# The experts' weight blocks, each requested as two transfers of 1 MB instead of one of 2 MB

**Trace summary.** How to read it: one execution, slowest core, us unless ns; L and a number is a source line. 1 busy time by engine, 2 the same in 40 slices (tenths; PEclk the granted TensorE clock), 3 DMA queues, 4 the chain that set the end, 5 groups by cost and what they waited for, 6 DMA issues and landing times.

```text
span 1766.6 us, 18969 instructions
## 1 busy us (share of the span) xinstructions
PE 1639.8 (93%) x7244; PEld 889.5 (50%) x7244; DVE 730.5 (41%) x1324; ACT 284.6 (16%) x623; POOL 25.1 (1%) x30
## 2 busy tenths in 40 slices
PE   5999999999989898898998988998999999999998
PEld 3467786433333242332332423332776878888743
DVE  3785432333313223233242232332134653777755
ACT  3123440301010010100100101000243334010000
POOL 0110000000000000000000000000000000000000
PEclk9999999999999999999999999999999999999999
DMA  9895235899999999999999999999533323344440
GB/s 380 300 345 148 95 111 227 317 431 429 430 430 431 428 431 429 430 431 429 431 428 430 429 430 431 429 430 415 205 101 138 137 103 143 143 170 164 150 183 24
DMA packets 85535, 537.21 MB, mean 304 GB/s; under 512 B 6080, under 2 KB 7488, under 8 KB 59872
## 3 DMA queue, kind: packets, MB, share of 16 engines
q1 hardware_dynamic: 81664, 530.60, 74.1%
q10 hardware_dynamic: 3808, 5.78, 0.9%
HBM read 535.31 MB, written 1.05 MB: 304 GB/s over the span
## 4 chain that ended last, share of the span: by engine, by line
PE 67%; DMA 27%; DVE 4%; DVEq 1%; ACT 1%; issue 1%; POOL 0%; ACTq 0%; SPq 0%
PE ps L1924 22%; PE ps L2299 20%; DMA ring<-in_w_up 12%; DMA ring<-in_w_gate 10%; PE ps L2641 6%; PE ps L2829 5%; DMA ring<-in_w_down 4%; PE ps L2279 3%; PE ps L2361 2%; DMA ring<-in_w_ada 2%; PE ps L2742 1%; DVE arena L1146 1%; PE ps L2160 1%; PE ps L2111 0%; PE ps L2135 0%
## 5 line engine op out<-in xcount | busy, mean ns | idle before, releaser
L2299 PE MATMUL ps<-ring,arena 128*64 128x512 f32 x2288 | 513.1, 597 | 55.5 <-DMA ring<-in_w_gate 27.4
L2299 PEld LDWEIGHTS ps<-ring,arena 128*64 128x64 f32 x2288 | 161.2, 137 | 389.3 <-issue 314.3
L1924 PE MATMUL ps<-arena,ring 128*128 128x256 f32 x896 | 199.9, 381 | 0.3 <-ACT arena L772 0.3
L2299 PE MATMUL ps<-arena 128*64 128x512 f32 x784 | 177.8, 598 | 12.9 <-DMA arena<-in_w_up 6.0
L1924 PEld LDWEIGHTS ps<-arena,ring 128*128 128x128 f32 x896 | 168.4, 190 | 33.2 <-issue 6.8
L1924 PE MATMUL ps<-ring,arena 128*128 128x512 f32 (+1 forms) x480 | 162.9, 494 | 1.5 <-ACT arena L890 1.3
L845 ACT ACTIVATE arena<-ps 128x512 f32<-128x512 f32 x32 | 19.1, 597 | 670.6 <-PE ps L2340 670.6
L1924 PEld LDWEIGHTS ps<-ring,arena 128*128 128x128 f32 x480 | 90.2, 190 | 64.1 <-issue 56.1
L2299 PEld LDWEIGHTS ps<-arena 128*64 128x64 f32 x784 | 55.9, 138 | 121.0 <-issue 101.9
L1431 DVE TENSOR_TENSOR arena<-ps,arena 128x512 f32<-128x512 f32 x32 | 22.1, 692 | 201.9 <-PE ps L2299 201.9
L1456 DVE TENSOR_TENSOR arena<-ps,g_moe 64x512 f32<-64x512 f32 x32 | 21.9, 683 | 189.8 <-PE ps L2299 189.8
(11 more groups left out here) (351 smaller groups left out, 1562.2 us busy)
## 6 DMA issues: line engine op xcount, KB each, us to landing
ring<-in_w_up SPq DMA_DIRECT2D x55, 2048.0 KB, 33.7
ring<-in_w_down SPq DMA_DIRECT2D x55, 2048.0 KB, 31.9
ring<-in_w_gate SPq DMA_DIRECT2D x49, 2048.0 KB, 33.2
ring<-in_w_in SPq DMA_DIRECT2D x23, 2048.0 KB, 8.0
arena<-in_w_up SPq DMA_DIRECT2D x17, 2048.0 KB, 29.7
arena<-in_w_down SPq DMA_DIRECT2D x17, 2048.0 KB, 31.9
arena<-in_w_gate SPq DMA_DIRECT2D x15, 2048.0 KB, 30.8
ring<-in_w_ada SPq DMA_DIRECT2D x12, 2048.0 KB, 17.1
```

Source lines behind the costliest of these rows:

```text
L1924: last = pe.matmul(dst, a, b, start=k == 0, stop=k == len(terms) - 1)
L2299: mm = pe.matmul(dst[CAP * g:CAP * g + CAP, :], stationary(half, c), w[:, c, 512 * g:512 * g + 512], start=half == 0 and c == 0, stop=half ...
```

**Old kernel.**

| what | value |
|---|---|
| time, median of 3 (lowest, highest) | 1767.17 us (1766.91, 1770.47) |
| the profiled execution's own time | 1768.41 us |
| its span in the profile | 1766.6 us |
| TensorE busy | 1639.8 us, 93% |
| VectorE busy | 730.5 us, 41% |
| ScalarE busy | 284.6 us, 16% |
| all transfers | 537.21 MB, mean 304 GB/s |

**Computes.**

```python
def expert_block(args):
    xe, e = args
    gate = jnp.minimum(xe @ w_gate[e] + b_gate[e], SWIGLU_LIMIT)
    up = jnp.clip(xe @ w_up[e] + b_up[e], -SWIGLU_LIMIT, SWIGLU_LIMIT)
    act = (up + 1) * (gate * jax.nn.sigmoid(SWIGLU_ALPHA * gate))
    return act @ w_down[e] + b_down[e]      # w_gate[e], w_up[e], w_down[e]: 1024 x 1024
...
y = yb[dest] * sorted_w[:, None].astype(h.dtype)
return jax.ops.segment_sum(y, sorted_tok, num_segments=t)
```

**Patch.** A block is requested as two transfers, of two rows of each partition each, one after the other on the same queue; both add to the block's semaphore. The counts that TensorE waits for are doubled accordingly, so that it waits for both.

```diff
@@ moe_loads
-            return before + (2 if k == ASIDE else moe_place(k) // MRING + (2 if s == MRING - 1 else 1))
+            return before + 2 * (2 if k == ASIDE else moe_place(k) // MRING + (2 if s == MRING - 1 else 1))
@@ block_load
                 src = t[("w_gate", "w_up", "w_down")[m]][bass.ds(g * EG + q, 1), half * 512:half * 512 + 512, :]
-                sp_.dma_start(moe_block(k).rearrange("p c n -> p (c n)"),
-                              src.rearrange("e (p c) n -> p (e c n)", c=4)).then_inc(moe_loaded(k), 16)
+                src = src.rearrange("e (p c) n -> p (e c) n", c=4)
+                for c in (0, 2):
+                    sp_.dma_start(moe_block(k)[:, c:c + 2, :], src[:, c:c + 2, :]).then_inc(moe_loaded(k), 16)
@@ halves
-                    pe.wait_ge(moe_loaded(b), u * (16 * GROUP_BLOCKS // MRING) + 16 * moe_loads(b))
+                    pe.wait_ge(moe_loaded(b), u * (32 * GROUP_BLOCKS // MRING) + 16 * moe_loads(b))
```

**Estimate beforehand.** The prediction took the DMA engines to bound the expert stage; over some 180 blocks, 8 KB runs would cost +10 us by rate or +14 us by packet cost, taken as +11, giving 1778 us, range 1769 to 1787.

**After the run.** Run time went up by 0.62%.

| | before | after |
|---|---|---|
| median (lowest, highest) | 1768.15 us (1766.91, 1770.47), 4 runs | 1780.20 us (1777.56, 1782.29), 4 runs |
| profiled execution, its span | 1768.41 us, 1766.6 us | 1780.18 us, 1778.4 us |
| a group of four experts | 117.08 us | 118.63 us |
| a block of 2.097 MB | 4.878 us | 4.943 us |

The kernel became slower: the ratio is 1.0062, with a 95% interval from 1.005 to 1.0074. The medians are 12.05 us apart, a quotient of 1.0068.

What follows compares the result with a forecast made beforehand.

Steps and rivals of the forecast that it cites:

- the price: Expert stage: extra time from loads with smaller runs while the DMA engines are full, over 180 blocks, taken as +11 us.
- the first window: Start of the kernel before: a load in 8 KB runs moved 425 GB/s, read as 4.934 us a block.
- the same sum: Expert stage: at 425 GB/s a block takes 0.057 us more; over 180 blocks this makes +10 us.
- The second window: Start of the kernel before: a load in 2 KB runs moved 387 GB/s, read as 10 ns a packet, +14 us.
- The rival: Expert stage: packet cost hidden, finer transfers close gaps between blocks, up to 432 GB/s, about 1763 us; faster had 0.08.
- these early rates: Start of the kernel before: 425 GB/s in 8 KB runs and 387 GB/s in 2 KB runs.
- One step: SyncE's queue: extra issues cost nothing, because SyncE mostly waits for free buffers and its queue holds several blocks in advance.

**Why the prediction was right.**

The kernel went from 1768.15 to 1780.20 us, and the main cause is the length of the contiguous run, not the number of transfers. A packet of 8 KB took 309 ns in its DMA engine where one of 16 KB took 611, so the same bytes cost 7 ns more for each further packet while the engines are full. Cutting each partition's 16 KB into two packets of 8 KB, with one transfer per block as before, made a block 0.059 us longer and the kernel 1.007 times as long. Doubling the transfers with the runs kept at 16 KB cost 0.004 us a block and left the kernel at 1.0003. The two add to 0.063 us, and the change cost 0.065.

The prediction said that the DMA engines bound the expert stage. They do: their share is 1.01 before and after, the rate went from 430 to 424 GB/s, and the expert stage became 11.4 us longer while the whole span became 11.8 us longer. Nothing took the loss up on the way, because TensorE, busy some 104 of 117 us, waits for weights in every group.

It said that nothing would be gained: TensorE waits for both halves, so a half that lands earlier starts no matmul. The waits of TensorE for weights became longer, not shorter (those for the gate weights went from 27.4 to 31.2 us in total).

It took the price from two loads with shorter runs near the start of the kernel before. The load in runs of 8 KB gave 425 GB/s, or +10 us; the load in runs of 2 KB gave 10 ns a packet, or +14 us; it took +11 and 1778 us. Measured were +12.05 us and 1780.20 us. The mechanism was right; that the price came so near is in part luck. In its 6 us the first window held 243 packets of 8 KB, but also 122 of 4 KB and 115 of 512 B from another queue, and in the other four kernels, none of which changes that load, it reads 427 or 428 GB/s. At 428 the same sum gives about +4 us. The second window held packets of 2 KB almost alone (1130), and its 10 ns a packet are above the 7.3 and 7.7 ns that one transfer per block showed in runs of 8 and 4 KB; why a packet of 2 KB costs more there is open.

The rival was that these early rates are depressed by the small loads beside them, that a packet's cost is hidden while the engines stream, and that finer transfers close gaps up to 432 GB/s. Small loads did run beside the load of 8 KB. But the cost is there in full streams, it grew about threefold with three times the further packets (0.059 us for 8, 0.184 us for 24), and there were no gaps to close.

The Trainium skill, in "DMA: Bandwidth & Descriptors", section "Why small descriptors are slow (HBM only)", says that a packet carries a fixed overhead of about three cycles inside a DMA engine, and finds joining of descriptors worth it only up to 256 B. The traces here agree that a packet has a fixed cost, 7.3 to 7.7 ns, without showing where it arises; but at 8 KB against 16 KB it was still 0.6% of this kernel. The same page of the Trainium skill, section "Anatomy of one DMA — SWDGE (gpsimd) path", which is about transfers that GpSimd issues, calls the semaphore write's gap on this chip tiny; here, with SyncE issuing, the 0.004 us per further transfer are small too.

One step was half right. The prediction had further issues on SyncE cost nothing, since SyncE mostly waits for free buffers. They cost next to nothing, the 0.004 us a block of the doubled transfers. But SyncE mostly stopped waiting for buffers: that wait fell from 789.3 us to 129.3, an issue went from 0.33 to some 2 us, and SyncE came to hold 21% of the chain of waits. With runs of 8 KB and one transfer per block, SyncE waited 385.5 us for buffers and had 1% of the chain, and the kernel was as slow (1780.99 us). The DMA engines' share stayed at 1.01 in all three, so the queue behind SyncE was full without being the limit.

**What to carry to other kernels.**

Where the DMA engines are full, count the packets, which here were as long as the run that is contiguous on both sides (up to 16 KB), and not the transfers: a block of 2 MB could be split over the partitions into two transfers for next to nothing, but not along a partition's run. When the price is taken from a load in the same trace whose runs have the length that the change will make, look at what else moves in that window: a few us with another queue's packets in them gave anything from +4 to +10 us here. A queue that shows up on the chain behind full engines can be their backlog, as here; compare its share with the rate that the engines moved before giving it the blame.

**What the runs showed that was not expected.**

SyncE appears to be held at an issue when enough is under way: an issue took 0.33 us before and, where SyncE was held, some 2 us after the change, 4.4 us with one transfer in runs of 8 KB and 4.8 us with runs of 4 KB. How much was under way is an estimate from the median landing time of the up weights and the time per transfer. After the change it is about 11 transfers of 1 MB (27.4 / 2.47), which is 5.5 blocks, against 6.9 blocks before (33.7 / 4.878), 6.7 with two transfers in runs of 16 KB (32.8 / 4.882), 6.6 with one transfer in runs of 8 KB (32.6 / 4.937) and 4.7 with runs of 4 KB (23.8 / 5.062). So shorter runs make the lead shorter, and at runs of 8 KB two transfers in place of one do too (6.6 to 5.5). In packets, with one signal for each transfer, that is about 100, 112 and 155 per engine in the three kernels with shorter runs, so a fixed number of packets does not explain where the queue stops; that was not tried and stays open.
